# Modulation of a hybrid layer's head: five slices as column sums and three on VectorE become three as rows and five on VectorE, without the filling matmuls

## The chip, the cores and the metric

The kernel runs on the 8 cores of one Trainium2 chip, four on each of two dies. All cores run the same program; the first layer is computed by each of them whole, the second layer each for its own 128 tokens. No core waits for another. The metric is the time of the slowest core in microseconds (us).

## The reference, cut to what matters

```python
c_act = jax.nn.silu(c)                        # c: (1, 1024)
mod = c_act @ w_mod + b_mod                   # w_mod: (1024, 3072)
shift, scale, gate = jnp.split(mod, 3, axis=-1)
h = rmsnorm(x, g_pre) * (1.0 + scale[:, None]) + shift[:, None]     # x: (1, 1024, 1024)
proj = h @ w_in                               # the projections of three mixers
...
x = x + gate[:, None] * rmsnorm(y, g_post)    # then a whole second layer
```

Only shift and scale, the first 2048 columns of `mod`, belong to the part that is changed. Everything in float32; the projections are made as three products of a high and a low part.

## The kernel before

The program has five blocks with a barrier of all engines between them: the head with the projections, then the three mixers and the output of the first layer, then the second layer. The change touches the head, the first part of the first block.

**Loads.** SP issues them in this order: `c`, the first 512 tokens of `x` in four tiles, chunk 0 of `w_in` (`load_weights(sp, 0)`, two loads of 400 KB), the shift and scale columns of `w_mod` (8 MB, five loads of 2, 2, 2, 1 and 1 slices), the last 512 tokens of `x` (2 MB), and chunk 1 of `w_in`. A slice k of `w_mod` is a tile of 128 rows by 2048 columns, 1 MB; row p of it belongs to element `KT*p + k` of `c`, so `mod` is the sum over the eight slices and the 128 rows.

**Tokens.** ScalarE squares and sums the four tiles, VectorE scales them, TensorE transposes them (32 transposes, L282), and ScalarE and VectorE copy the results to `hT` (L381, L520).

**Modulation.** VectorE adds slices 0, 2 and 4, each times its column of `c_act`, into `mod_sum` (L525, L528). TensorE does slices 1, 3, 5, 6 and 7 with `column_sums`: a slice's 128x128 blocks are the stationary operand, one after another, and the column of `c_act` is the moving one, so that 16 matmuls leave 16 columns of 128 sums in PSUM. After slice 5 it sums `mod_sum` over its rows in the same way, against a column of ones. Behind each of the five slices stand eight bfloat16 matmuls of 512 columns whose result nobody reads (`keep_busy`, L287). The last matmul of slice 7 raises `mod_full`. VectorE then adds the six sets of columns (L533), adds the bias (L536, L537), makes `(1 + scale) * g_pre` (L540) and raises `mod_ready`.

**Chunk 0.** VectorE scales `hT` row tile by row tile (L515), ScalarE makes the high parts (L389), VectorE the low ones (L481), and TensorE starts the matmuls of chunk 0 (L340). The high and low parts of the weights of a chunk are made ahead of that: `w_highs(v)` on ScalarE (L395) when the load has landed, `w_lows(v)` on VectorE (L488), which stands behind the sums of the slices in VectorE's order. Each further chunk's weights are loaded when an earlier chunk is done (`unit_full`), so SP's issues of L203 from the third chunk on mark the ends of chunks.

Of the kernel before, what the change touches and what calls it, by code (L numbers as in the profile page):

```python
# [13 lines left out]
ALU = mybir.AluOpType  # L14
ACT = mybir.ActivationFunctionType
AX = mybir.AxisListType
# [4 lines left out]
P = 128  # L21
D = 1024
# [64 lines left out]
def build(nc, a, out):  # L87
# [8 lines left out]
    def sem(name, software_dma=False):  # L96
        handle = nc.alloc_semaphore(name=prefix[-1] + name)
        if not software_dma:
            held.append(handle)
        return handle  # L100
# [28 lines left out]
    def sems(name, n):  # L129
        return [sem(f"{name}{i}") for i in range(n)]  # L130

    with ctx:
# [4 lines left out]
        busy_rows = masks[:, 0:2, :].rearrange("p i n -> p (i n)").bitcast(mybir.dt.bfloat16)  # L137
# [10 lines left out]
        DVE_SLICES, PE_SLICES = (0, 2, 4), (1, 3, 5, 6, 7)  # L148
        SETS = len(PE_SLICES) + 1
# [13 lines left out]
        mod_total = col[:, 208:224]  # L163
# [4 lines left out]
        c_ready, mod_full, mod_ready, a_vec = sem("c_ready"), sem("mod_full"), sem("mod_ready"), sem("a_vec")  # L168
        mod_sums, gate_sums, h_scaled = sem("mod_sums"), sem("gate_sums"), sem("h_scaled")
# [83 lines left out]
        with nc.Block() as block:  # L253
            @block.sync
            def _(sp):
                sp.dma_start(c_col, a["c"].rearrange("b (p k) -> p (b k)", k=KT)).then_inc(c_in, 16)
                for i in range(TT // 2):
                    sp.dma_start(x_tile(i), a["x"][0, P * i:P * (i + 1), :]).then_inc(x_in[i], 16)
                load_weights(sp, 0)
                for n, (k0, k1) in enumerate(MOD_LOADS):  # L260
                    sp.dma_start(w_mod[:, k0:k1, :], w_mod_rows[:, k0:k1, 0:2 * D]).then_inc(wmod_in[n], 16)
                sp.dma_start(x_last[:, :, :], a["x"][0, TH:T, :].rearrange("(i p) n -> p i n", p=P)).then_inc(x_in[TT // 2], 16)
                load_weights(sp, 1)
                sp.wait_ge(hT_full, KT)
                sp.wait_ge(mod_full, 1)
                sp.dma_start(gate_bias[:, :], a["b_mod"][:, 2 * D:3 * D].to_broadcast([P, D])).then_inc(gbias_in, 16)
                for v in range(2, 2 * NC):
                    sp.wait_ge(unit_full, v - 1)
                    load_weights(sp, v)
                    if v < 6:  # L270
                        k = slice(2 * (v - 2), 2 * (v - 1))
                        sp.dma_start(w_gate[:, k, :], w_mod_rows[:, k, 2 * D:3 * D]).then_inc(wgate_in[v - 2], 16)
                sp.wait_ge(ak_ready, 2)
                sp.dma_start(ak[64:P, 1, :], ak[0:64, 0, :]).then_inc(ak_swapped, 16)
                sp.dma_start(ak[0:64, 1, :], ak[64:P, 0, :]).then_inc(ak_swapped, 16)
                sp.wait_ge(ak_swapped, 32)

            @block.tensor
            def _(pe):
# [5 lines left out]
                def keep_busy(bank, count):  # L285
                    for _ in range(count):
                        nc.tensor.matmul(ps[:, bank, :], busy_rows[:, 0:P], busy_rows[:, 0:512], start=True, stop=True)  # L287

                def column_sums(at0, rows, by):
                    for n in range(2 * NT):  # L290
                        mm = nc.tensor.matmul(ps[:, 0, 2 * NT * at0 + n:2 * NT * at0 + n + 1], rows[:, P * n:P * (n + 1)], by,
                                              start=True, stop=True)
                    return mm
# [9 lines left out]
                pe.wait_ge(c_ready, 1)  # L303
                for n, k in enumerate(PE_SLICES):
                    pe.wait_ge(wmod_in[LOAD_OF[k]], 16)
                    mm = column_sums(n, w_mod[:, k, :], c_act[:, k:k + 1])
                    if k == DVE_SLICES[-1] + 1:
                        pe.wait_ge(mod_sums, len(DVE_SLICES))
                        column_sums(SETS - 1, mod_sum, ones[:, 0:1])
                    keep_busy(1, 8)  # L310
                mm.then_inc(mod_full, 1)
# [49 lines left out]
            def _(act):  # L361
# [35 lines left out]
                w_highs(0)  # L397
                h_highs(0)
# [77 lines left out]
            def _(dve):  # L476
# [26 lines left out]
                nc.vector.memset(eps_col, EPS).then_inc(eps_ready, 1)  # L503

                def normed(half):
# [3 lines left out]
                    dve.wait_ge(a_vec, 4 * half + 1)  # L509
# [11 lines left out]
                dve.wait_ge(c_ready, 1)  # L521
                for i, k in enumerate(DVE_SLICES):
# [3 lines left out]
                    else:  # L526
# [3 lines left out]
                w_lows(0)  # L530
                dve.wait_ge(cols_in, 16)
                dve.wait_ge(mod_full, 1)
                nc.vector.tensor_reduce(mod_total, ps[:, 0, 0:2 * NT * SETS].rearrange("p (s n) -> p n s", s=SETS), AX.X,  # L533
                                        ALU.add).then_inc(a_vec, 1)
                dve.wait_ge(a_vec, 2)
                nc.vector.tensor_tensor(scale_col, mod_total[:, NT:2 * NT], mod_cols[:, NT:2 * NT], ALU.add).then_inc(a_vec, 1)  # L536
                nc.vector.tensor_tensor(shift_col, mod_total[:, 0:NT], mod_cols[:, 0:NT], ALU.add).then_inc(a_vec, 1)  # L537
                dve.wait_ge(a_vec, 4)
# [1791 lines left out]
```

## Time and profile before

| | |
|---|---|
| median of 3 runs | 1283.9 us (1278.59 to 1285.2) |
| profiled execution, its own time | 1290.1 us |
| its span, slowest core (core 7) | 1288.3 us |
| spans of all cores | 1273.5 to 1288.3 us; core 0 1276.9, core 1 1282.1 |
| granted TensorE clock, mean of a core | 0.900 (core 7) to 0.919 (core 3) |
| die 0 and die 1, median core | 1277.0 us at 0.916, 1284.1 us at 0.904 |
| PE, DVE, ACT, POOL busy on core 7 | 89%, 51%, 31%, 17% |

The span runs from the first to the last instruction of a core. The granted clock is a share of 2.4 GHz. Times in the trace are of core 7 unless another core is named.

### The profile page before, as it was taken

How to read it: one execution, taken by the hardware profiler on the slowest of the kernel's cores; microseconds unless marked ns; L12 is line 12 of the kernel's file. 1: busy time of each engine (PE TensorE's matmuls, PEld its weight loads, DVE VectorE, ACT ScalarE, POOL GpSimd, SP SyncE). 2: the span in 40 equal slices, each digit the busy share in tenths (PEclk: the TensorE clock that was granted, in tenths of full speed). 3: DMA queues.
4: the chain of work that ended last, by engine and by line, in shares of the span. 5: the costliest groups of instructions: out<-in, count | busy, mean ns of one | idle time of the engine just before them, and what ended most of it. 6: DMA issues, size and time to landing. Idle time of an engine off the chain costs nothing. (4 is left out here: it accounts for less than half of the span.)

```text
span 1288.3 us, 17647 instructions; the slowest of 8 cores (1273.5 to 1288.3 us)
## 1 busy us (share of the span) xinstructions
PE 1142.9 (89%) x7163; PEld 1001.4 (78%) x7163; DVE 654.5 (51%) x1216; ACT 393.5 (31%) x726; POOL 223.9 (17%) x343
## 2 busy tenths in 40 slices
PE   3999999999997948898789994899988799979987
PEld 3778899878995947777577874759868776879987
DVE  2153312234413539998755447269999736114521
ACT  3052222322225546777723222030000124101100
POOL 1000000000000349920015000001888200000000
PEclk9688888999997869999858997989998899889999
DMA  9426323233331000000035005506013460157854
GB/s 284 174 82 166 96 75 90 67 91 91 97 82 22 1 26 1 2 1 1 1 121 176 1 1 202 194 1 248 14 66 136 162 226 1 66 196 266 298 181 154
DMA packets 23072, 133.98 MB, mean 104 GB/s; under 512 B 3952, under 2 KB 4800, under 8 KB 17104
## 3 DMA queue, kind: packets, MB, share of 16 engines
q1 hardware_dynamic: 21008, 128.54, 30.6%
q10 hardware_dynamic: 1760, 4.31, 1.1%
q8 instruction: 57, 0.93, 0.3%
q0 software_dynamic: 224, 0.01, 0.2%
q14 instruction: 23, 0.19, 0.1%
HBM read 131.80 MB, written 0.52 MB: 103 GB/s over the span
## 5 line engine op out<-in xcount | busy, mean ns | idle before, releaser
L488 DVE TENSOR_TENSOR w_in_low<-w_in_ring,w_in_high 128x1024 fp32r<-128x1024 f32 (+2 forms) x52 | 61.4, 1186 | 188.2 <-ACT w_in_high L395 188.2
L335 PE MATMUL ps<-w_in_high,h_split 128*128 128x256 f32 x672 | 148.4, 289 | 0.0
L335 PEld LDWEIGHTS ps<-w_in_high,h_split 128*128 128x128 f32 x672 | 118.7, 201 | 0.0
L1545 PE MATMUL ps<-own_h_T,weight_ring 128*128 128x130 f32 (+1 forms) x704 | 92.0, 295 | 10.9 <-DVEq L2113 10.9
L1545 PEld LDWEIGHTS ps<-own_h_T,weight_ring 128*128 128x128 f32 x704 | 90.8, 201 | 12.1 <-DVEq L2113 11.3
L340 PE MATMUL ps<-h_split,w_in_high 128*128 128x512 f32 (+2 forms) x288 | 85.0, 404 | 1.6 <-DVE h_split L481 1.6
L1545 PE MATMUL ps<-h_T,weight_ring 128*128 128x130 f32 x704 | 80.6, 278 | 3.7 <-DVE h_T L2205 3.7
L1545 PEld LDWEIGHTS ps<-h_T,weight_ring 128*128 128x128 f32 x704 | 80.4, 193 | 4.0 <-DVE h_T L2205 4.0
L395 ACT CAST w_in_high<-w_in_ring 128x1024 fp32r<-128x1024 f32 (+2 forms) x52 | 52.6, 1017 | 100.7 <-DMA w_in_ring<-in_w_in 100.7
L335 PE MATMUL ps<-w_in_high,h_high_first 128*128 128x256 f32 x224 | 68.1, 304 | 0.0
L335 PE MATMUL ps<-w_in_low,h_high_first 128*128 128x256 f32 x224 | 67.6, 302 | 0.0
L340 PEld LDWEIGHTS ps<-h_split,w_in_high 128*128 128x128 f32 (+2 forms) x288 | 54.1, 188 | 16.2 <-issue 1.8
L335 PE MATMUL ps<-w_in_low,h_split 128*128 128x256 f32 x224 | 63.4, 283 | 0.0
L782 POOL CAST ident_bf<-masks 128x128 bf16<-128x128 f32 x1 | 0.3, 290 | 322.9 <-POOLq L253 322.9
L1778 POOL TENSOR_TENSOR conv_T<-conv_T,conv_term 128x130 f32<-128x130 f32 x90 | 49.4, 549 | 7.5
L335 PEld LDWEIGHTS ps<-w_in_high,h_high_first 128*128 128x128 f32 x224 | 48.8, 218 | 0.3 <-issue 0.3
L335 PEld LDWEIGHTS ps<-w_in_low,h_high_first 128*128 128x128 f32 x224 | 48.8, 218 | 0.3 <-issue 0.3
L1162 DVE TENSOR_TENSOR_SCAN stick_a<-masks,stick_b 128x128 f32<-128x128 f32 (+7 forms) x32 | 46.7, 1459 | 1.1
L1747 PE MATMUL ps<-feed_forward_T,weight_ring 128*128 128x128 f32 x352 | 41.0, 281 | 4.9 <-DVE feed_forward_T L2210 4.9
L1747 PEld LDWEIGHTS ps<-feed_forward_T,weight_ring 128*128 128x128 f32 x352 | 40.8, 198 | 5.1 <-DVE feed_forward_T L2210 5.1
L1775 POOL TENSOR_SCALAR conv_term<-gated_u,channel_columns 128x130 f32<-128x130 f32 x90 | 43.1, 479 | 8.8
L1035 PE MATMUL ps<-av_sv,stick_T 128*128 128x64 f32 x288 | 43.4, 306 | 1.3 <-DVE gates L1132 1.3
(407 smaller groups left out, 2477.2 us busy)
## 6 DMA issues: line engine op xcount, KB each, us to landing
weight_ring<-in_win SPq DMA_DIRECT2D x12, 2048.0 KB, 8.7
w_in_ring<-in_w_in SPq DMA_DIRECT2D x44, 512.0 KB, 5.5
weight_ring<-in_up SPq DMA_DIRECT2D x11, 2048.0 KB, 8.4
weight_ring<-in_down SPq DMA_DIRECT2D x8, 1408.0 KB, 7.2
w_mod_shift_scale<-in_w_mod SPq DMA_DIRECT2D x3, 2048.0 KB, 25.1
w_mod_gate<-in_w_mod SPq DMA_DIRECT2D x4, 1024.0 KB, 9.5
w_out<-in_w_out SPq DMA_DIRECT2D x2, 2048.0 KB, 12.2
stream<-in_x SPq DMA_DIRECT2D x1, 4096.0 KB, 30.9
```

Of the source, the lines that this page charges most:

```text
L335: mm = nc.tensor.matmul(ps[:, b + i // 2, WIDE * (i % 2):WIDE * (i % 2 + 1)], h[:, k, P * i:P * (i + 1)], w, start=start, stop=stop)
L340: mm = nc.tensor.matmul(ps[0:width, b + g, :], w[:, first:first + width], h[:, k, :], start=start, stop=stop)
L395: nc.scalar.copy(w_tile(w_parts_in[0], v, k0, k1), w_tile(w_ring, v, k0, k1)).then_inc(wi_high, 1)
L488: nc.vector.tensor_tensor(w_tile(w_parts_in[1], v, k0, k1), w_tile(w_ring, v, k0, k1), w_tile(w_parts_in[0], v, k0, k1).bitcast(F32), ALU. ...
L782: nc.gpsimd.tensor_copy(ident_b[:, :], ident).then_inc(masks_b, 1)
L1035: mm = nc.tensor.matmul(ps[:, 7, SD * h:SD * (h + 1)], sb_T[:, u % 2, s, :], avsv[:, s, P + SD * h:P + SD * (h + 1)], start=(s == 0), stop ...
L1162: nc.vector.tensor_tensor_scan(e[:, ::-1], ones[:, 0:1].to_broadcast([P, w]), b[:, ::-1], 0.0, ALU.mult, ALU.add).then_inc(st_vec, 1)
L1545: mm = nc.tensor.matmul(ps[:, b + j // 2, width * (j % 2):width * (j % 2 + 1)], w[:, k, P * j:P * (j + 1)], x[:, k, first:first + width], ...
L1747: mm = nc.tensor.matmul(ps[:, b, 0:P], w[:, k, :], actT[:, k, :], start=(k == 0), stop=(k == FT - 1))
L1775: nc.gpsimd.tensor_scalar(pool_term[:, :], x_t, w_t, 0.0, ALU.mult, ALU.add).then_inc(pool_step, 1)
L1778: ins = nc.gpsimd.tensor_tensor(y, y, pool_term[:, :], ALU.add)
```

## The change

The slices are divided anew: VectorE adds 0, 2, 3, 5 and 7 into `mod_sum`, TensorE takes 1, 4 and 6. On TensorE the operands change places: the column of `c_act`, repeated four times (`c_rows`), is stationary, and the slice is moving in four pieces of 512 columns; the results are four equal rows in four banks, added up over the slices. `mod_sum` is added last, against four columns of ones. ScalarE and VectorE copy two banks each to `mod_rows`, and 16 transposes turn the rows to columns in bank 0. The filling matmuls, the sum over six sets and the second pass per set go. Chunk 0 of `w_in` is loaded behind the five loads of `w_mod`.

```diff
-        DVE_SLICES, PE_SLICES = (0, 2, 4), (1, 3, 5, 6, 7)
-        SETS = len(PE_SLICES) + 1
+        DVE_SLICES, PE_SLICES = (0, 2, 3, 5, 7), (1, 4, 6)
+        ROWS = 4
+        c_rows = at("c_on_four_rows", 46592, KT, ROWS)
+        mod_rows = at("shift_scale_rows", 46640, 2 * D, parts=ROWS)
...
-                load_weights(sp, 0)
                 for n, (k0, k1) in enumerate(MOD_LOADS):
                     sp.dma_start(w_mod[:, k0:k1, :], w_mod_rows[:, k0:k1, 0:2 * D]).then_inc(wmod_in[n], 16)
+                load_weights(sp, 0)
...
-                def keep_busy(bank, count):
-                    for _ in range(count):
-                        nc.tensor.matmul(ps[:, bank, :], busy_rows[:, 0:P], busy_rows[:, 0:512], start=True, stop=True)
-
-                def column_sums(at0, rows, by):
-                    for n in range(2 * NT):
-                        mm = nc.tensor.matmul(ps[:, 0, 2 * NT * at0 + n:2 * NT * at0 + n + 1], rows[:, P * n:P * (n + 1)], by,
-                                              start=True, stop=True)
-                    return mm
+                def add_to_rows(four, rows, first=False, last=False):
+                    for j in range(4):
+                        mm = nc.tensor.matmul(ps[0:ROWS, 4 + j, :], four, rows[:, 512 * j:512 * (j + 1)], start=first, stop=last)
+                        if last:
+                            mm.then_inc(rows_full, 1)
...
-                pe.wait_ge(c_ready, 1)
+                pe.wait_ge(crep_ready, 1)
                 for n, k in enumerate(PE_SLICES):
                     pe.wait_ge(wmod_in[LOAD_OF[k]], 16)
-                    mm = column_sums(n, w_mod[:, k, :], c_act[:, k:k + 1])
-                    if k == DVE_SLICES[-1] + 1:
-                        pe.wait_ge(mod_sums, len(DVE_SLICES))
-                        column_sums(SETS - 1, mod_sum, ones[:, 0:1])
-                    keep_busy(1, 8)
-                mm.then_inc(mod_full, 1)
+                    add_to_rows(c_rows[:, k, :], w_mod[:, k, :], first=(n == 0))
+                pe.wait_ge(mod_sums, len(DVE_SLICES))
+                add_to_rows(ones[:, 0:ROWS], mod_sum, last=True)
+                for n in range(2 * NT):
+                    j = n // 4
+                    pe.wait_ge(rows_free[j % 2], j // 2 + 1)
+                    tr = nc.tensor.transpose(ps[:, 0, ROWS * n:ROWS * (n + 1)], mod_rows[:, P * n:P * (n + 1)],
+                                             ident[0:ROWS, 0:ROWS])
+                tr.then_inc(mod_full, 1)
...
                 w_highs(0)
+                for j in (0, 2):
+                    act.wait_ge(rows_full, j + 1)
+                    nc.scalar.copy(mod_rows[:, 512 * j:512 * (j + 1)], ps[0:ROWS, 4 + j, :]).then_inc(rows_free[0], 1)
                 h_highs(0)
...
                 nc.vector.memset(eps_col, EPS).then_inc(eps_ready, 1)
+                dve.wait_ge(c_ready, 1)
+                nc.vector.tensor_copy(c_rows[:, :, :], c_act.unsqueeze(2).to_broadcast([P, KT, ROWS])).then_inc(crep_ready, 1)
...
                 w_lows(0)
+                for j in (1, 3):
+                    dve.wait_ge(rows_full, j + 1)
+                    nc.vector.tensor_copy(mod_rows[:, 512 * j:512 * (j + 1)], ps[0:ROWS, 4 + j, :]).then_inc(rows_free[1], 1)
                 dve.wait_ge(cols_in, 16)
                 dve.wait_ge(mod_full, 1)
-                nc.vector.tensor_reduce(mod_total, ps[:, 0, 0:2 * NT * SETS].rearrange("p (s n) -> p n s", s=SETS), AX.X,
-                                        ALU.add).then_inc(a_vec, 1)
-                dve.wait_ge(a_vec, 2)
-                nc.vector.tensor_tensor(scale_col, mod_total[:, NT:2 * NT], mod_cols[:, NT:2 * NT], ALU.add).then_inc(a_vec, 1)
-                nc.vector.tensor_tensor(shift_col, mod_total[:, 0:NT], mod_cols[:, 0:NT], ALU.add).then_inc(a_vec, 1)
+                made_cols = ps[:, 0, 0:2 * NT * ROWS].rearrange("p (n r) -> p n r", r=ROWS)
+                nc.vector.tensor_tensor(scale_col, made_cols[:, NT:2 * NT, 0], mod_cols[:, NT:2 * NT], ALU.add).then_inc(a_vec, 1)
+                nc.vector.tensor_tensor(shift_col, made_cols[:, 0:NT, 0], mod_cols[:, 0:NT], ALU.add).then_inc(a_vec, 1)
```

## Rows read from the trace of the kernel before

**Rows 1.** Chain that ended last: the earliest of its listed pieces (start us, us).

```profile
783.58 13.68 DMA ffn_cols<-in_ffn_cols
```

**Rows 2.** Timeline of the head: start us, us, engine, line, operation, what it waited for.

```profile
27.96 1.27 DVE L525 TENSOR_SCALAR shift_scale_by_row<-w_mod_shift_scale,col 128x2048 f32<-128x2048 f32 x1
...
28.14 5.50 PE L291 MATMUL ps<-col,w_mod_shift_scale 128*128 128x1 f32 x32 [0.83 <-ACT hT L381]
30.45 2.35 DVE L528 SCALAR_TENSOR_TENSOR shift_scale_by_row<-w_mod_shift_scale,col,shift_scale_by_row 128x2048 f32<-128x2048 f32 x1 [1.22 <-DMA w_mod_shift_scale<-in_w_mod]
...
33.50 3.39 PE L287 MATMUL ps<-masks 128*128 128x512 bf16 x8
...
36.16 2.35 DVE L528 SCALAR_TENSOR_TENSOR shift_scale_by_row<-w_mod_shift_scale,col,shift_scale_by_row 128x2048 f32<-128x2048 f32 x1 [3.35 <-DMA w_mod_shift_scale<-in_w_mod]
...
47.37 6.96 PE L291 MATMUL ps<-masks,shift_scale_by_row 128*128 128x1 f32 x32
...
68.30 0.26 DVE L533 TENSOR_REDUCE col<-ps 128x16 f32<-128x96 f32 x1 [27.99 <-PE ps L291]
...
68.59 0.17 DVE L536 TENSOR_TENSOR col<-col 128x8 f32<-128x8 f32 x1
...
71.14 0.68 PE L340 MATMUL ps<-h_high_first,w_in_high 128*100 128x512 f32 x2
```

**Rows 3.** Timeline of SP: two issues; DMA view, the second one's size and us to landing.

```profile
3.20 0.56 SPq L203 DMA_DIRECT2D w_in_ring<-in_w_in  x1
11.44 1.02 SPq L261 DMA_DIRECT2D w_mod_shift_scale<-in_w_mod  x1
w_mod_shift_scale<-in_w_mod SPq DMA_DIRECT2D x1, 1024.0 KB, 31.0
```

**Rows 4.** Stretches: us, length, PE busy (count), granted clock, DMA share, GB/s.

```profile
30.00:36.00 6.00, 6.00 (x24) 0.50 1.00 355
37.00:39.00 2.00, 2.00 (x21) 1.00 1.00 330
77.00:100.00 23.00, 23.00 (x93) 0.81 0.47 127
220.00:240.00 20.00, 20.00 (x154) 0.84 0.26 65
1061.00:1063.00 2.00, 2.00 (x7) 0.50 0.00 0
```

**Rows 5.** Timeline of PE and one line's durations (min/median/max ns), later stages.

```profile
1061.70 3.02 PE L1699 MATMUL ps<-keys_rotated,q_rotated 128*128 128x512 f32 x4
1068.45 1.88 PE L1699 MATMUL ps<-keys_rotated,q_rotated 128*128 128x512 f32 x4
411.76 0.99 PE L762 MATMUL ps<-masks,exp_m_rows 4*128 4x4 f32 x8
L415 ACT ACTIVATE log_i_rows<-ps,col x2: 682/682/683, 84.0 to 254.7; 4x512 f32<-4x512 f32 x2
```

**Rows 6.** Core 0: first matmuls, ends of chunks 0 and 1, a stretch's clock.

```profile
70.46 0.67 PE L340 MATMUL ps<-h_high_first,w_in_high 128*100 128x512 f32 x2
81.80 0.80 SPq L203 DMA_DIRECT2D w_in_ring<-in_w_in  x2
93.00 0.80 SPq L203 DMA_DIRECT2D w_in_ring<-in_w_in  x2
100.00:150.00 50.00, 50.00 (x263) 1.00 0.40 139
```

**Rows 7.** Core 1: first matmuls and the end of chunk 0.

```profile
79.13 1.33 PE L340 MATMUL ps<-h_high_first,w_in_high 128*100 128x512 f32 x2
91.86 0.80 SPq L203 DMA_DIRECT2D w_in_ring<-in_w_in  x2
```

**Rows 8.** Core 7: ends of chunks 0 and 1.

```profile
83.29 0.80 SPq L203 DMA_DIRECT2D w_in_ring<-in_w_in  x2
95.90 0.80 SPq L203 DMA_DIRECT2D w_in_ring<-in_w_in  x2
```

More of the change, by code:

```diff
@@ L136, in build @@
         ident, later, causal, strict, nstrict, ones, swap128, swap64 = (masks[:, i, :] for i in range(8))
-        busy_rows = masks[:, 0:2, :].rearrange("p i n -> p (i n)").bitcast(mybir.dt.bfloat16)
         col = at("col", 1024, 512)
@@ L162, in build @@
         mod_cols = col[:, 304:328]
-        mod_total = col[:, 208:224]
         shift_col, scale_col = (col[:, 336 + NT * i:336 + NT * (i + 1)] for i in range(2))
@@ L168, in build @@
         c_ready, mod_full, mod_ready, a_vec = sem("c_ready"), sem("mod_full"), sem("mod_ready"), sem("a_vec")
+        crep_ready, rows_full, rows_free = sem("crep_ready"), sem("rows_full"), sems("rows_free", 2)
         mod_sums, gate_sums, h_scaled = sem("mod_sums"), sem("gate_sums"), sem("h_scaled")
@@ L508, in normed @@
                     nc.vector.reciprocal(rstd[:, tiles], root[:, tiles]).then_inc(a_vec, 1)
-                    dve.wait_ge(a_vec, 4 * half + 1)
+                    dve.wait_ge(a_vec, 3 * half + 1)
                     for i in range(TT)[tiles]:
@@ L520, in _ @@
                     nc.vector.tensor_copy(hT[:, k, 0:TH], hT_unit(k)).then_inc(hT_free[1], 1)
-                dve.wait_ge(c_ready, 1)
                 for i, k in enumerate(DVE_SLICES):
@@ L530, in _ @@
                 w_lows(0)
+                for j in (1, 3):
+                    dve.wait_ge(rows_full, j + 1)
+                    nc.vector.tensor_copy(mod_rows[:, 512 * j:512 * (j + 1)], ps[0:ROWS, 4 + j, :]).then_inc(rows_free[1], 1)
                 dve.wait_ge(cols_in, 16)
                 dve.wait_ge(mod_full, 1)
-                nc.vector.tensor_reduce(mod_total, ps[:, 0, 0:2 * NT * SETS].rearrange("p (s n) -> p n s", s=SETS), AX.X,
-                                        ALU.add).then_inc(a_vec, 1)
-                dve.wait_ge(a_vec, 2)
-                nc.vector.tensor_tensor(scale_col, mod_total[:, NT:2 * NT], mod_cols[:, NT:2 * NT], ALU.add).then_inc(a_vec, 1)
-                nc.vector.tensor_tensor(shift_col, mod_total[:, 0:NT], mod_cols[:, 0:NT], ALU.add).then_inc(a_vec, 1)
-                dve.wait_ge(a_vec, 4)
+                made_cols = ps[:, 0, 0:2 * NT * ROWS].rearrange("p (n r) -> p n r", r=ROWS)
+                nc.vector.tensor_tensor(scale_col, made_cols[:, NT:2 * NT, 0], mod_cols[:, NT:2 * NT], ALU.add).then_inc(a_vec, 1)
+                nc.vector.tensor_tensor(shift_col, made_cols[:, 0:NT, 0], mod_cols[:, 0:NT], ALU.add).then_inc(a_vec, 1)
+                dve.wait_ge(a_vec, 3)
                 nc.vector.scalar_tensor_tensor(scale_col, scale_col, 1.0, mod_cols[:, 2 * NT:3 * NT], ALU.add,
```

## The prediction, made before the change was run

> **What bounds the kernel now.** I read the page first: PE is busy 89% of the span (the table above), so the kernel is bound by TensorE as a whole; but the piece of the chain that is listed first begins at 783.58, after the barrier ahead of the last block, and says nothing of the head [rows 1]. What the head is worth has to be read there. No core waits for another and each block ends in a barrier, so a head that ends earlier moves everything behind it, unless the clock takes it back.
>
> The timeline of the head comes next. The reader is to see that PE has no gap from 28.14 to 71.14, the first matmul of chunk 0, and that little of it is wanted work: slice 1 takes 5.50 us, eight filling matmuls behind it 3.39, and so on for five slices, with 6.96 for the sum of `mod_sum` between them [rows 2]. VectorE is the witness: when its L533 starts at 68.30 it has waited 27.99 us for PE. The DMA is not late: the last load of `w_mod` is issued at 11.44 and lands 31.0 later, at 42.4 [rows 3]. So 26 us lie between the last byte and L533. PE's own queue sets the end of the head.
>
> The stretches show the clock. While the one-column matmuls run it is 0.50 (1.2 GHz); after eight fillers it is 1.00 (2.4 GHz), then it falls again [rows 4]. In chunk 0 it begins at 1.00 and goes to 0.81 from about 77.
>
> **The change part by part.**
>
> *Loads.* SP issues chunk 0 (800 KB) behind `w_mod`; the first issue of `w_mod` moves to 3.20 [rows 3]. The queue stays full: at 30 to 36 us the DMA share is 1.00 [rows 4]. Two megabytes landed between 30.45 and 36.16, the two waits of VectorE's L528 that the DMA ended: 359 KB per us [rows 2]. 800 KB are 2.2 us, so each slice lands 2.2 us earlier, slices 4 and 5 at 33.9 and slice 7 at 40.2. Chunk 0 now lands where slice 7 did, at 42.4. `x`'s last tokens and chunk 1 keep their place.
>
> *VectorE.* The copy to `c_rows` is one small instruction ahead of work that cannot start before the tokens are there; it costs nothing, and if that cover went it would be some 0.2 us, as L536 [rows 2]. The sums: slice 0 at 28.0 (1.27), then 2, 3, 5 at 2.35 each [rows 2] give 36.3, so VectorE is waiting when slice 7 lands at 40.2, and ends at 42.6.
>
> *TensorE, three slices.* The nearest row of a float32 matmul of 512 moving columns is L1699, two records per instruction; four records take 1.88 with the drain, some 1.72 without, at full clock: 0.86 an instruction, 3.4 a slice [rows 5]. Slice 1 from 28.1 to 31.6, slice 4 from 33.9 to 37.3, slice 6 to 40.8. All end before 42.6, so they are free at full clock. At 0.50 each slice would take 6.9: 28.1, 35.0, 41.9, 48.8; then PE is late by 6.2. I take full speed: slices are dense 512-column streams, like the fillers that lifted the clock [rows 4].
>
> *The last sum.* It starts at 42.6 and takes 3.4 at full clock (46.0), 6.9 at 0.50 (49.5). Before it PE has idled about 2 us. After a wait of 2.6 us in the later stage the clock was 0.50 [rows 4] and four records took 3.02 instead of 1.88, 1.1 us more [rows 5]. I take that: 47.1.
>
> *Copies and transposes.* A 4-row bank costs ScalarE 0.68 (L415) [rows 5]; VectorE's I take as the same, bounds 0.2 (L536) and 1.27 (L525, a wider tile, from SBUF) [rows 2]. Only bank 3's lies behind the last matmul, and the first twelve transposes lie beside it: eight 4x4 transposes take 0.99, about 0.11 apart at 0.50 [rows 5], so sixteen are 1.8 us, and `mod_full` comes at 48.9. If each were to wait out its copy, 0.7 more.
>
> *Weights of chunk 0.* ScalarE's two casts, 1.6 us, stand ahead of its copies and now wait for 42.4: done at about 43.4, when bank 0 is first full. VectorE's `w_lows(0)`, 1.9 us before, ends at about 44.5, and bank 1 is full then. Both are hidden, with some 1.5 us to spare before bank 3; each microsecond that chunk 0 lands later than 44 moves `mod_full` by one.
>
> *VectorE at the end.* L533 goes, 0.29 us up to L536's start [rows 2]. From `mod_full` (68.3) to the first matmul of chunk 0 were 2.84 us [rows 2]; 2.55 now: 51.5 instead of 71.14, a gain of 19.6.
>
> *Without fillers.* Ahead of chunk 0 now stand transposes of four columns and a wait of 2.5 us, so it starts at 0.50. Core 1 shows the price: it started cold, its first pair of matmuls took 1.33 instead of core 0's 0.67, and its chunk 0 took 12.73 us against core 0's 11.34 [rows 6, 7]. That is 1.4 us, given back. If the clock is up all the same, nothing.
>
> **The sum.** 19.6 - 1.4 = 18.2 us off the profiled execution: 1288.3 becomes a span of 1270.1, its own 1290.1 becomes 1271.9. That execution lay 6.2 above the median of the runs, 1283.9; I put the gain to the median: 1265.7, say 1266. The other cores gain too, core 1 most (79.13 to about 51), so none of them replaces core 7 at its old time.
>
> A rule speaks of the later clock. Core 7 ran at 0.81 from 77 on while core 0 ran at 1.00 [rows 4, 6]; core 7's chunk 1 took 12.61 us, core 0's 11.20 [rows 6, 8]. The Trainium skill (TensorE: Matmul & The Clock Gate, "What's actually happening") puts the 13/16 clock down to a peak-current limit of a die that sets in 5 to 20 us after a third core begins dense matmuls. By that rule die 0 would have been at 0.81 as well; it was not, so the trace agrees for one die only.
>
> **Rivals.**
>
> 1. *The row matmuls run at half clock.* With four stationary columns the array does little, and the transposes ahead may leave the clock down. For it: 0.50 under the one-column stream [rows 4]. Against: those stream one column, these 512. Slices end at 48.8, the sum at 55.7, transposes at 57.4, chunk 0 at 60.0: a gain of 11.1, less 1.4, so 1274.
>
> 2. *Both dies fall to 0.81.* Core starts lay apart before (70.46 on core 0, 79.13 on core 1) [rows 6, 7]; now the DMA sets them and all start within some 2 us, on die 0 as on die 1. The 0.81 costs 1.41 us per 11.20 [rows 6, 8], 12.6%; over the 150 us that it lasted on core 7, from 77 until between 220 and 240 [rows 4], that is 17 us for the cores of die 0. Core 1, at 1282.1, gains 27 in the head, loses 17 and ends at about 1272, 2 above core 7's 1270. The median lay 4.4 below core 7's span, so 1268. By the skill's rule above this is what should happen.
>
> 3. *The 0.81 stretch is lighter.* The stretch on die 1 does not come, or is shorter: up to 17 us more gain for it. Core 0, at 1276.9 less 18.2, is then the slowest: a span of 1258.7, 4.4 less as a median, 1254; a shorter stretch gives up to 1261.
>
> 4. *Chunk 0's weights are late.* If its load is served beside the 2 MB of `x` behind it, it lands up to 5.7 us later (2 MB at the rate above), 48.1; with cast and `w_lows` `mod_full` is at some 52, 3 us later: 1269.
>
> 5. *Slower.* One mechanism: the die's 0.81 clock, entered 20 us sooner, does not end at about 230 us but holds on through the mixers. At 12.6% the head's 18 us are used up after some 145 us more of dense work, which is the point from which it decides; held over 230 us more it costs 29: 1295. For it: the level is granted, not chosen, and differs between dies under equal work. Against: the later work is thinner than the projections.
>
> **How the numbers follow.** Forecast as worked out (1262 to 1270 by its own bounds: full clock everywhere gives 1262.5, the half-clock last sum 1268, core scatter the rest): 0.52. Rival 1: 0.12. Rival 2: 0.12. Rival 3: 0.10. Rival 4: 0.06. Rival 5: 0.04. The last 0.04 are for a time within 0.5% (6.4 us, about what a measurement of this kernel can tell from no change), a mixture of 1 and a shortened 5. The range from 1257 to 1275 holds cases 1, 2, 4, the forecast and half of rival 3. Faster 0.92, same 0.04, slower 0.04.
>
> **What would show it.** Right: L291 and L287 gone; twelve row matmuls that end before the last sum of VectorE; that one ends at 42 to 43, right after the last load; PE's sum and transposes done by 47 to 51; first L340 at 50 to 54; the first microseconds of chunk 0 at 0.50. The end of chunk 0 at about 64 to 66 instead of 83.29. Wrong: matmuls of the rows 1.7 us apart (rival 1); L395 of chunk 0 later than 44 (rival 4); a gain in the head that is not there in the span (clock). The prediction fails above all if the clock of the 300 us behind the head is not the same as before.

## The result and the profile after

| | before | after |
|---|---|---|
| median of all runs | 1284.55 us (6 runs) | 1272.8 us (6 runs) |
| profiled execution | 1290.1 us | 1273.22 us |
| span of the slowest core | 1288.3 us (core 7) | 1271.4 us (core 0) |
| spans of all cores | 1273.5 to 1288.3 us | 1245.8 to 1271.4 us |
| first matmul of chunk 0, mean of 8 cores (least, most) | 71.85 us (66.16, 79.13) | 49.79 us (48.64, 53.15) |
| end of chunk 0, mean of 8 cores | 83.78 us | 62.81 us |

The ratio of after to before, runs disturbed by the slower state of a die left out on both sides, is 0.9854, 95% interval 0.9815 to 0.9892. Before at 1283.9 this is 1265.2 us (1260 to 1270); the forecast was 1266. Run again later, the changed kernel had a ratio of 0.9798 (0.9762 to 0.9833). The two agree at the edge of their intervals.

The head is the place to look first. The timeline of the kernel after, core 0, from the last copies of the transposed tokens to chunk 0:

```profile
26.05 1.28 DVE L529 TENSOR_SCALAR shift_scale_by_row<-w_mod_shift_scale,col 128x2048 f32<-128x2048 f32 x1
26.24 3.59 PE L288 MATMUL ps<-w_mod_shift_scale,c_on_four_rows 128*4 128x512 f32 x8 [0.83 <-ACT hT L381]
27.44 4.81 DVE L532 SCALAR_TENSOR_TENSOR shift_scale_by_row<-w_mod_shift_scale,col,shift_scale_by_row 128x2048 f32<-128x2048 f32 x2
33.24 2.35 DVE L532 SCALAR_TENSOR_TENSOR shift_scale_by_row<-w_mod_shift_scale,col,shift_scale_by_row 128x2048 f32<-128x2048 f32 x1 [0.99 <-DMA w_mod_shift_scale<-in_w_mod]
33.26 8.73 PE L288 MATMUL ps<-w_mod_shift_scale,c_on_four_rows 128*4 128x512 f32 x16 [3.43 <-DMA w_mod_shift_scale<-in_w_mod]
39.68 2.35 DVE L532 SCALAR_TENSOR_TENSOR shift_scale_by_row<-w_mod_shift_scale,col,shift_scale_by_row 128x2048 f32<-128x2048 f32 x1 [4.09 <-DMA w_mod_shift_scale<-in_w_mod]
...
42.00 0.86 ACT L395 CAST w_in_high<-w_in_ring 128x800 fp32r<-128x800 f32 x1 [0.22 <-DMA w_in_ring<-in_w_in]
42.08 3.60 PE L288 MATMUL ps<-shift_scale_by_row,masks 128*4 128x512 f32 x8
43.14 0.57 ACT L400 COPY shift_scale_rows<-ps 4x512 f32<-4x512 f32 x1 [0.28 <-PE ps L288]
...
45.61 1.25 PE L309 MATMUL ps<-masks,shift_scale_rows 4*128 4x4 f32 x16
45.72 0.68 DVE L537 COPY shift_scale_rows<-ps 4x512 f32<-4x512 f32 x1 [1.04 <-PE ps L288]
...
46.97 0.17 DVE L541 TENSOR_TENSOR col<-ps,col 128x8 f32<-128x8 f32 x1 [0.57 <-PE ps L309]
...
49.51 0.67 PE L340 MATMUL ps<-h_high_first,w_in_high 128*100 128x512 f32 x2 [2.65 <-DVE h_split L484]
```

Read against [rows 2]: PE no longer runs through from the tokens to chunk 0. It waits 3.43 us for the load of slices 4 and 5, and the brackets on VectorE now name the DMA: 4.09 us for slice 7. That slice lands at 39.65, by the DMA view (issued at 6.95):

```profile
w_mod_shift_scale<-in_w_mod SPq DMA_DIRECT2D x1, 1024.0 KB, 32.7
```

Between this landing and `mod_full` lie 7.3 us, where 26 us lay before. The clock of the same core, PE alone, in the columns of [rows 4]:

```profile
26.00:30.00 4.00, 3.59 (x8) 1.00 0.98 322
33.00:37.00 4.00, 3.75 (x6) 0.61 1.01 340
37.00:41.00 4.00, 4.00 (x11) 0.96 0.95 279
42.00:45.50 3.50, 3.42 (x8) 1.00 0.99 341
49.50:51.00 1.50, 1.49 (x7) 0.98 0.61 246
51.00:54.00 3.00, 3.00 (x9) 0.50 0.10 38
```

Slice 1 and the last sum ran at 1.00. The pair of slices 4 and 6, after the wait of 3.43 us, began at 0.50 and took 8.73 us in place of two times 3.4. Cores 4, 6 and 7 did the same after waits of 2.81 to 3.75 us. On cores 1, 2, 3 and 5 the wait was 2.01 to 2.26 us, the pair took 7.03 at full clock, and PE then waited for VectorE's last sum. Core 1, and the sum of core 2, the only one that lost the clock there:

```profile
33.36 7.03 PE L288 MATMUL ps<-w_mod_shift_scale,c_on_four_rows 128*4 128x512 f32 x16 [2.01 <-DMA w_mod_shift_scale<-in_w_mod]
42.20 3.60 PE L288 MATMUL ps<-shift_scale_by_row,masks 128*4 128x512 f32 x8 [1.82 <-DVE shift_scale_by_row L532]
...
44.09 5.23 PE L288 MATMUL ps<-shift_scale_by_row,masks 128*4 128x512 f32 x8 [2.58 <-DVE shift_scale_by_row L532]
```

On core 0 chunk 0 began at 1.00 and was thrown to 0.50 after 1.4 us of work. It ended at 62.41, and chunk 1 at 73.61 (core 0's own issues of SP, against 81.80 and 93.00 in [rows 6]):

```profile
62.41 0.80 SPq L204 DMA_DIRECT2D w_in_ring<-in_w_in  x2
...
73.61 0.81 SPq L204 DMA_DIRECT2D w_in_ring<-in_w_in  x2
```

Behind the head the clock decides which core is the slowest. Two stretches of PE of core 0 of the kernel after:

```profile
80.00:200.00 120.00, 120.00 (x844) 1.00 0.43 111
230.00:340.00 110.00, 110.00 (x643) 0.81 0.34 87
```

and the second of them on core 7 of the same execution:

```profile
230.00:340.00 110.00, 110.00 (x758) 1.00 0.29 100
```

The stretch at 0.81 that cores 4 to 7 had from 77 on before [rows 4] is gone from there. Another one, of the same length, sits on cores 0 and 1 from about 210 to 369. Their first block ends at 371, the first block of cores 3 to 7 at 352 to 354. Cores 2 to 7 stayed at 1.00 in both stretches.

### The profile page after: what moved, and what is told of

Read it like the earlier page. It is cut to its first block and busy times, and to the rows that moved or that the text cites. A ratio compares the mean times of both kernels' runs of the same rounds, so it can differ in the third digit from the quotient of the medians.

```text
span 1271.4 us, 17286 instructions; the slowest of 8 cores (1245.8 to 1271.4 us)
## 1 busy us (share of the span) xinstructions
PE 1120.4 (88%) x6979; PEld 973.3 (77%) x6979; DVE 661.7 (52%) x1220; ACT 394.8 (31%) x728; POOL 224.1 (18%) x343
## 5 line engine op out<-in xcount | busy, mean ns | idle before, releaser
L335 PE MATMUL ps<-w_in_high,h_split 128*128 128x256 f32 x672 | 153.1, 297 | 0.0
L335 PEld LDWEIGHTS ps<-w_in_high,h_split 128*128 128x128 f32 x672 | 122.3, 211 | 0.0
L340 PE MATMUL ps<-h_split,w_in_high 128*128 128x512 f32 (+2 forms) x288 | 88.5, 419 | 1.6 <-DVE h_split L484 1.6
L340 PEld LDWEIGHTS ps<-h_split,w_in_high 128*128 128x128 f32 (+2 forms) x288 | 57.1, 198 | 16.9 <-issue 1.8
L335 PE MATMUL ps<-w_in_low,h_split 128*128 128x256 f32 x224 | 68.1, 304 | 0.0
L335 PE MATMUL ps<-w_in_high,h_high_first 128*128 128x256 f32 x224 | 63.8, 285 | 0.0
L335 PE MATMUL ps<-w_in_low,h_high_first 128*128 128x256 f32 x224 | 63.4, 283 | 0.0
L335 PEld LDWEIGHTS ps<-w_in_low,h_split 128*128 128x128 f32 x224 | 49.3, 220 | 0.0
L335 PEld LDWEIGHTS ps<-w_in_low,h_high_first 128*128 128x128 f32 x224 | 43.0, 192 | 0.2 <-issue 0.2
```

The lines of the kernel that those rows point to most:

```text
L335: mm = nc.tensor.matmul(ps[:, b + i // 2, WIDE * (i % 2):WIDE * (i % 2 + 1)], h[:, k, P * i:P * (i + 1)], w, start=start, stop=stop)
L340: mm = nc.tensor.matmul(ps[0:width, b + g, :], w[:, first:first + width], h[:, k, :], start=start, stop=stop)
```

## The experiments

The numbers of the head in this section are means over the eight cores of a profile. Two profiles of the changed kernel itself differ by 1.1 us in the first matmul of chunk 0 (49.79 and 48.66), so about 1 us is what such a mean can tell. Cold means at a granted clock of 0.50, warm at 1.00.

| kernel | end of VectorE's sums | first matmul of chunk 0 | chunk 0 takes | end of chunk 0 | ratio to before (95%) |
|---|---|---|---|---|---|
| before | 38.08 | 71.85 | 11.93 | 83.78 | 1 |
| e1 before, no fillers | 37.93 | 68.84 | 13.12 | 81.95 | 0.9993 (0.9953 to 1.0032) |
| e2 before, loads moved | 35.86 | 73.10 | 11.87 | 84.96 | 1.0016 (0.9987 to 1.0045) |
| e9 columns, new division | 42.51 | 56.91 | 13.38 | 70.28 | 0.9897 (0.976 to 1.0034) |
| e4 rows, old division | 35.23 | 51.48 | 12.91 | 64.38 | none |
| e3 after, chunk 0 first | 44.60 | 52.37 | 13.36 | 65.73 | 0.983 (0.9801 to 0.9859) |
| after | 42.05 | 49.79 | 13.02 | 62.81 | 0.9854 (0.9815 to 0.9892) |
| e5 after, again | 41.12 | 48.66 | 13.07 | 61.73 | 0.9798 (0.9762 to 0.9833) |
| e6 after, warm start | 41.83 | 49.35 | 11.36 | 60.71 | 0.9794 (0.9739 to 0.985) |
| e7 after, 19 us late | 41.82 | 68.25 | 11.48 | 79.73 | 0.9966 (0.9923 to 1.0009) |
| e8 halves and warm start | 41.68 | 48.36 | 11.36 | 59.73 | 0.9783 (0.9742 to 0.9825) |
| e10 six slices | 35.78 | 44.71 | 13.56 | 58.27 | 0.9745 (0.9643 to 0.9848) |

**e1: the fillers alone.**

```diff
-                    keep_busy(1, 8)
```

> The kernel before with its five groups of eight filling matmuls taken out, nothing else. My theory: fillers took time themselves (5 x 3.4 us) but lifted the clock for the slice behind them, so without them all six passes of 16 one-column matmuls run at 0.50 and take 6.9 us each: from 28.1 the last would end at 69.5 against 68.3 before, chunk 0 would start about 1 us later and cold (1.4 us more). Time within 0.3% of before. Rival (the fillers were the waste that the change removed): the head ends 17 us sooner, at about 51, and the time falls by 1.3%.

The ratio is 0.9993: no change. The head ended 3.0 us sooner in the mean, chunk 0 took 1.2 more. The timeline of core 7 of this run shows six passes of 32 records without a gap:

```profile
27.46 17.03 PE L291 MATMUL ps<-col,w_mod_shift_scale 128*128 128x1 f32 x96 [0.83 <-ACT hT L380]
44.35 6.97 PE L291 MATMUL ps<-masks,shift_scale_by_row 128*128 128x1 f32 x32
51.18 13.79 PE L291 MATMUL ps<-col,w_mod_shift_scale 128*128 128x1 f32 x64
```

6.9 us each, as at 0.50, but for the first, which began at 1.00. In the kernel before, four groups of fillers (13.3 us on core 7) lay ahead of `mod_full`, and the four passes behind them took 3.8 to 4.0 us each instead of 6.9: about 12 us bought for 13. The idea held, that they paid for themselves and no more, but I had put the head without them a microsecond later, and it was 3 sooner. The 3 come mostly from cores 1 and 3 of the kernel before. On core 1 no group lifted the clock:

```profile
32.36 6.83 PE L291 MATMUL ps<-col,w_mod_shift_scale 128*128 128x1 f32 x32
39.05 3.57 PE L287 MATMUL ps<-masks 128*128 128x512 bf16 x8
42.41 6.83 PE L291 MATMUL ps<-col,w_mod_shift_scale 128*128 128x1 f32 x32
```

It paid for fillers and slow passes, and that is why its chunk 0 began at 79.13 [rows 7]. On core 3 two groups of four did so, and its chunk 0 began at 77.24.

**e2: the order of the loads alone**, in the kernel before.

```diff
-                load_weights(sp, 0)
                 for n, (k0, k1) in enumerate(MOD_LOADS):
                     sp.dma_start(w_mod[:, k0:k1, :], w_mod_rows[:, k0:k1, 0:2 * D]).then_inc(wmod_in[n], 16)
+                load_weights(sp, 0)
```

> The kernel before with chunk 0 of w_in loaded behind w_mod, nothing else. My theory: PE works without a gap from 28.1 in the head, so earlier slices change nothing; mod_full stays at 67 to 69 and the time within 0.3% of before. Rival (the loads set the head): mod_full 2.2 us earlier.

VectorE's sums end 2.2 us sooner, 35.86 against 38.08, and nothing follows from it: chunk 0's first matmul is at 73.10, within the scatter that the fillers make (66.17 to 82.55 over the cores), and the ratio is 1.0016. `mod_full` was not at 67 to 69 on every core, as I had put it, but between 63 and 80; the rival's 2.2 us sooner is not there in the mean.

**e3: the order of the loads taken back**, in the changed kernel; the diff of e2 the other way round.

> The changed kernel with chunk 0 of w_in loaded ahead of w_mod again. My theory: the head now ends by the last slice of w_mod, so the slice lands about 2.2 us later and so do the end of VectorE's sums, the transposes and chunk 0's first matmul (51.7 instead of 49.5). In the time of the kernel that is 0.2%, less than it can tell. Rival (PE bounds the new head as well): less than 0.7 us later.

VectorE's sums end 2.6 to 3.5 us later than in the two profiles of the changed kernel, and chunk 0's first matmul comes 2.6 to 3.7 us later, by a forecast of 2.2. The same move that was worth nothing before is worth its whole 800 KB now. In the time, 0.983 cannot be told from the changed kernel.

**e4: rows with the old division.**

```diff
-        DVE_SLICES, PE_SLICES = (0, 2, 3, 5, 7), (1, 4, 6)
+        DVE_SLICES, PE_SLICES = (0, 2, 4), (1, 3, 5, 6, 7)
```

> The changed kernel with the old division, slices 0, 2, 4 on VectorE and 1, 3, 5, 6, 7 on TensorE as rows. My theory: the row form does nearly all of it, and PE has room for five slices at 3.4 us each: slice 7 lands at about 39.7, is done at about 43.5, the sum of mod_sum at 47, the first matmul of chunk 0 at about 51 instead of 49.5. Rival (the division matters, because row matmuls beside waits run at half clock): 5 and more us later than in the changed kernel.

Chunk 0 starts at 51.48, 1.7 and 2.8 us later than in the changed kernel's profiles; the forecast was 1.5. Core 4:

```profile
25.80 17.33 PE L288 MATMUL ps<-w_mod_shift_scale,c_on_four_rows 128*4 128x512 f32 x40 [0.83 <-ACT hT L381]
42.96 3.60 PE L288 MATMUL ps<-shift_scale_by_row,masks 128*4 128x512 f32 x8
```

Five slices in 17.33 us are 3.47 each: the price taken from L1699 [rows 5], on four stationary columns. Its runs were too few for a ratio; the profiled execution took 1276.16 us, with a stretch at 0.81 in the projections of cores 0, 1, 6 and 7 and another in the last block of cores 2 and 3.

**e9: columns with the new division**, the new order of loads and no fillers.

```diff
-        DVE_SLICES, PE_SLICES = (0, 2, 4), (1, 3, 5, 6, 7)
+        DVE_SLICES, PE_SLICES = (0, 2, 3, 5, 7), (1, 4, 6)
...
-                    mm = column_sums(n, w_mod[:, k, :], c_act[:, k:k + 1])
-                    if k == DVE_SLICES[-1] + 1:
-                        pe.wait_ge(mod_sums, len(DVE_SLICES))
-                        column_sums(SETS - 1, mod_sum, ones[:, 0:1])
-                    keep_busy(1, 8)
-                mm.then_inc(mod_full, 1)
+                    column_sums(n, w_mod[:, k, :], c_act[:, k:k + 1])
+                pe.wait_ge(mod_sums, len(DVE_SLICES))
+                column_sums(SETS - 1, mod_sum, ones[:, 0:1]).then_inc(mod_full, 1)
```

> The kernel before with the new division (0, 2, 3, 5, 7 on VectorE; 1, 4, 6 on TensorE), the new order of loads and no fillers, but still with column sums on TensorE. My theory: the old form, 6.9 us a slice at 0.50, is what makes PE late. Slice 1 from 27 to about 33, 4 to about 41, 6 to about 48, the sum of mod_sum to about 55, so the first matmul of chunk 0 at about 58: 8 us later than in the changed kernel, 14 sooner than before. Rival (the division is what counts, and the form hardly): within 2 us of the changed kernel's 49 to 50.

Chunk 0 starts at 56.91, 15 us sooner than before and 7 to 8 later than in the changed kernel. Core 3, and then core 0:

```profile
28.34 19.26 PE L291 MATMUL ps<-col,w_mod_shift_scale 128*128 128x1 f32 x96 [0.83 <-ACT hT L378]
47.45 6.96 PE L291 MATMUL ps<-masks,shift_scale_by_row 128*128 128x1 f32 x32
...
25.84 3.70 PE L291 MATMUL ps<-col,w_mod_shift_scale 128*128 128x1 f32 x32 [0.83 <-ACT hT L378]
32.10 13.81 PE L291 MATMUL ps<-col,w_mod_shift_scale 128*128 128x1 f32 x64 [2.56 <-DMA w_mod_shift_scale<-in_w_mod]
45.78 6.96 PE L291 MATMUL ps<-masks,shift_scale_by_row 128*128 128x1 f32 x32
```

Core 0 shows what the two forms cost at the same clock. Slice 1 as columns took 3.70 us, and the clock from 26 to 29 was 1.00; as rows a slice takes 3.47 to 3.60. At full clock they cost nearly the same. What the row form gives is the clock: five slices and the sum in a row stayed at 1.00 (e4), while the column form fell to 0.50 and took 6.9 a slice.

So the parts don't add up. Of the 22 us by which chunk 0 starts sooner, the new division with the loads, and without fillers, gives 15 by itself (e9), and the row form with the loads, and without fillers, gives 20 by itself (e4). In e4, from slice 1 on, PE waited for no load on any core, and in e9 five cores waited 2.1 to 3.2 us ahead of slice 4 but none behind it: PE's own work still set the end. Only with both is PE's work short enough for the last slice's load to set it. The ratio, 0.9897, has an interval that reaches over 1 and tells nothing alone.

**e10: a quarter of the slices less.** Slices 6 and 7 are neither loaded nor added, so shift and scale lack their part.

```diff
-        DVE_SLICES, PE_SLICES = (0, 2, 3, 5, 7), (1, 4, 6)
-        MOD_LOADS = ((0, 2), (2, 4), (4, 6), (6, 7), (7, 8))
+        DVE_SLICES, PE_SLICES = (0, 2, 3, 5), (1, 4)
+        MOD_LOADS = ((0, 2), (2, 4), (4, 6))
```

> The changed kernel without slices 6 and 7: neither loaded nor added, so shift and scale lack a quarter of their sum; 2 MB fewer are loaded. My theory: the changed head ends by its last load, so without the last 2 MB (5.8 us at the rate seen) its end comes 5 to 6.5 us sooner, the first matmul of chunk 0 at 43 to 45, and the time 0.4% under the changed kernel's. Rival (TensorE's or VectorE's work bounds it, three row slices and five sums): the work left is shorter by one slice on each, so 3.4 us on TensorE or 4.7 on VectorE; or (the copies, transposes and the tokens' chain) no sooner at all.

VectorE's sums end 5.3 and 6.3 us sooner than in the two profiles of the changed kernel, as the load does. Chunk 0 starts 4.0 and 5.1 sooner. Between them comes PE. Core 3:

```profile
34.33 5.29 PE L288 MATMUL ps<-w_mod_shift_scale,c_on_four_rows 128*4 128x512 f32 x8 [3.27 <-DMA w_mod_shift_scale<-in_w_mod]
...
39.46 3.60 PE L288 MATMUL ps<-shift_scale_by_row,masks 128*4 128x512 f32 x8
```

VectorE was done at 36.7; PE came to the sum at 39.46, since slice 4 had begun cold. So it was on cores 3, 5 and 6 (5.29 us); on the others slice 4 took 3.60, and PE still had no gap before the sum. So the loads do bound the changed head, and PE's slices stand right behind them. The 5 to 6.5 us that I had put for chunk 0's start were missed, and the rivals' 3.4 and 4.7 us lie close to what it shows. This run alone does not shut them out; VectorE's wait for the load in the timeline of the result does. The ratio, 0.9745, has an interval too wide to tell a further 0.4%.

**e5: the changed kernel again**, beside the three that follow.

> The changed kernel once more, beside the others of this call. My theory: 1.4% under before, the first matmul of chunk 0 at 49 to 53 on all cores, and a stretch at 0.81 that falls on some die or none, at another place than in the first profile. Rival (the change itself keeps the stretch away from the first 200 us): no core at 0.81 before 200 us in this and the other runs with a short head.

The ratio is 0.9798, chunk 0 starts at 47.56 to 50.44. No core is at 0.81 in the projections.

**e6: ten fillers ahead of chunk 0.**

```diff
                 tr.then_inc(mod_full, 1)
+                keep_busy(1, 10)
                 pe.wait_ge(mod_ready, 1)
```

> The changed kernel with ten filling matmuls of 512 bfloat16 columns (2.2 us at full clock) between the last transpose and chunk 0, in the 2.5 us in which PE waits for VectorE. My theory: they keep the clock at 1.00, chunk 0 takes 11.4 us instead of 12.9 and each later piece comes 1.5 us sooner; 0.1% of the time. Rival (the clock falls during chunk 0 for another reason, or the fillers run at half clock and stand in chunk 0's way): chunk 0 starts up to 2 us later and ends no sooner.

Chunk 0 takes 11.36 us in place of 13.02 and 13.07, and starts no later. The clock of core 0 in the stretch in which the changed kernel's had been at 0.50:

```profile
51.00:54.00 3.00, 3.00 (x15) 1.00 0.03 11
```

15 records begin where 9 did. 1.7 us is 0.13%, less than the time can show: 0.9794 beside 0.9798.

**e7: the head's gain given back.** A hundred fillers ahead of chunk 0, at full clock.

```diff
                 tr.then_inc(mod_full, 1)
+                keep_busy(1, 100)
                 pe.wait_ge(mod_ready, 1)
```

> The changed kernel with a hundred filling matmuls ahead of chunk 0: 21.6 us at full clock, of which PE would have waited 2.5, so chunk 0 starts 19 us later than in the changed kernel, at about 68.5, near where it started before the change, and warm. My theory: what the head gains or loses goes to the end one for one, so the time is that of the kernel before within 0.5%. Rival (the head's gain is worth less, since the die's 0.81 stretch gives or takes it back; or the gain came from a shift of that stretch): the time stays nearer to that of the changed kernel.

Chunk 0 ends 18.0 us later than in e5 (79.73 against 61.73), 1.4% of before's 1283.9. The ratio rises from 0.9798 to 0.9966, by 1.7%, with intervals of 0.4% each. The first block ends 18.0 us later too (370.3 against 352.3 in the mean of the cores). So the head's microseconds go to the end about one for one, and none of the gain is needed from a better clock behind it. No core of this profile was at 0.81 in the projections either.

**e8: three additions at once.**

```diff
+                    if n == 0:
+                        keep_busy(1, 12)
...
-                pe.wait_ge(mod_sums, len(DVE_SLICES))
-                add_to_rows(ones[:, 0:ROWS], mod_sum, last=True)
+                for g in range(2):
+                    pe.wait_ge(mod_sums, len(DVE_SLICES) + g)
+                    add_to_rows(ones[:, 0:ROWS], mod_sum, last=True, banks=(2 * g, 2 * g + 1))
...
+                keep_busy(1, 10)
                 pe.wait_ge(mod_ready, 1)
...
+                        for edge in ((0, 2 * D),) if k != DVE_SLICES[-1] else ((0, D), (D, 2 * D)):
```

> The changed kernel with three additions: twelve filling matmuls between slices 1 and 4 (the 3.4 us in which PE waits for the load), VectorE's last slice in two halves of 1024 columns so that PE adds the first half while VectorE makes the second, and ten filling matmuls ahead of chunk 0. My theory: slices 4 and 6 run at full clock and end at about 40.3, the sum starts 1.2 us sooner and ends at 44.4 instead of 45.6, chunk 0 starts 1.2 us sooner and runs at full clock: its end comes 2.7 us sooner, 0.2%. Rival (the two halves cost VectorE more than they give, or the fillers hold up slice 4): no sooner than the changed kernel.

Chunk 0 ends at 59.73: 2.0 us sooner than in e5, 3.1 sooner than in the first profile of the changed kernel, 1.0 sooner than in e6. The fillers kept the pair of slices 4 and 6 at full clock, but the halves gave less than 1.2 us: the sum began 1.6 us behind the landing of slice 7 in the mean of the cores, against 2.45 in the changed kernel, so 0.8 sooner. On six of eight cores it began right behind the pair, without a wait, so PE itself came last there. Core 0 is one of them, and shows a second, smaller loss:

```profile
33.31 7.03 PE L293 MATMUL ps<-w_mod_shift_scale,c_on_four_rows 128*4 128x512 f32 x16
...
40.18 3.60 PE L293 MATMUL ps<-shift_scale_by_row,masks 128*4 128x512 f32 x8
...
41.72 0.86 ACT L404 CAST w_in_high<-w_in_ring 128x800 fp32r<-128x800 f32 x1 [0.47 <-DMA w_in_ring<-in_w_in]
...
42.49 1.05 ACT L409 COPY shift_scale_rows<-ps 4x512 f32<-4x512 f32 x2
...
43.52 1.27 DVE L548 COPY shift_scale_rows<-ps 4x512 f32<-4x512 f32 x2
43.71 1.54 PE L317 MATMUL ps<-masks,shift_scale_rows 4*128 4x4 f32 x16
```

The first bank is full at about 41.1, but ScalarE's copy stands behind the cast of chunk 0's weights, which land only then, and VectorE's copy stands behind `w_lows(0)`, which waits for that cast. The transposes take 1.54 us in place of 1.25. That is the fourth rival of the prediction: it was not the case in the changed kernel, and with the sum two microseconds sooner it costs 0.3 us on three of the eight cores. This is the fastest complete version by its head; its ratio of 0.9783 cannot be told from e5's.

**The stretches at 0.81 in the projections, over all profiles.** Each lowers the clock of two or four cores for about 160 us and makes their first block end 16 to 19 us later.

| profile | cores at 0.81 | from, to | behind the first matmul of chunk 0 |
|---|---|---|---|
| before | 4 to 7 | 76 to 237 | 6 |
| after | 0 and 1 | 210 to 369 | 160 |
| e1 (late head) | 6 and 7 | 228 to 388 | 160 |
| e4 | 0, 1, 6 and 7 | 211 to 371 | 160 |
| e9 | 4 and 5 | 217 to 377 | 160 |
| e2, e7 (late head); e3, e5, e6, e8, e10 (early head) | none | | |

In the projections the place is one of two, the same in the program whenever the head ends. The projections are made for two halves of the tokens, and a stretch begins some 6 us into the first half or some 5 into the second. On core 0 of the kernel after, the second half begins behind PE's only gap since chunk 0:

```profile
204.64 0.67 PE L340 MATMUL ps<-h_split,w_in_high 128*100 128x512 f32 x2 [1.59 <-DVE h_split L484]
```

and the clock falls behind it:

```profile
206.00:208.00 2.00, 2.00 (x11) 1.00 0.63 172
208.00:210.00 2.00, 2.00 (x10) 0.94 0.04 8
210.00:212.00 2.00, 2.00 (x9) 0.81 0.00 0
```

Whether a stretch comes is not decided by the head alone: it came with an early and with a late one, and stayed away with both. The place in the first half was taken once, in one of four profiles with a late head and in none of eight with an early one, too few to say that the head has no part in it; so the rival of e5, that the change keeps a stretch out of the first 200 us, is not shut out. What decides it stays open.

Nor are the projections the only place. In the last block cores 2 and 3 of e4 and cores 6 and 7 of e8 and of e10 ran at 0.81; in e8 and e10 the six other cores did the same work at 1.00. Cores 6 and 0 of e8:

```profile
1140.00:1180.00 40.00, 40.00 (x302) 0.81 0.74 245
1140.00:1180.00 40.00, 40.00 (x360) 1.00 0.79 293
```

The last block of these cores took 530 to 534 us, that of the other cores of these three profiles 504 to 512.

## Why the prediction was right or wrong, step by step

**PE's queue sets the head, the loads don't.** Shown by e2: 2.2 us sooner for VectorE, nothing for chunk 0.

**Loads 2.2 us sooner.** Slice 7 was put at 40.2 and landed at 39.65. Taking the move back costs 2.6 us and more (e3).

**VectorE's sums end at 42.6.** 42.03 on core 0.

**A row slice takes 3.4 us at full clock.** 3.59 with the drain for slice 1, 3.47 for five in a row (e4). The rival of a clock held at 0.50 by matmuls of four stationary columns did not come.

**Slices 4 and 6 at full clock.** This step missed on four cores of eight. On core 0 the wait was 3.43 us where 2.3 was put (31.6 to 33.9), for the tokens' chain ended 1.9 us sooner than on core 7 before and the load only 0.7, and behind it the clock was 0.50: 8.73 us in place of 6.9. It cost next to nothing, as they ended at 42.0, when VectorE's sum was just done. The cover was less than 0.1 us wide, not 1.8. On cores 1, 2, 3 and 5 the step came as put. The prediction charged a cold start for a wait of 2 us ahead of the last sum and none for one of 2.3 us ahead of slice 4; its reason for full clock, the dense stream, says nothing of the wait.

**The last sum takes 4.5 us, with 1.1 for a cold start.** Mis-sized: 3.60 on seven cores. On cores 0, 4, 6 and 7 the late pair left PE no wait before it: there the cold start was paid a step sooner, where it was hidden. On cores 1, 3 and 5 PE did wait, 1.5 to 1.8 us, and the clock was 1.00 all the same. Only on core 2, after 2.58 us, was the start cold, and it cost 1.6 us (5.23); core 2 began chunk 0 last, at 53.15.

**The weights of chunk 0, at 42.4 and hidden.** The second half landed at 42.0 on core 0, and ScalarE's first copy started 0.28 us after its cast, when the bank was full.

**Transposes 1.8 us.** 1.25 at full clock (the 1.8 was from a row at 0.50); `mod_full` at 46.95 where 48.9 was put.

**From `mod_full` to chunk 0, 2.55 us.** 2.56. The first matmul at 49.51 and the forecast of 51.5 differ by the terms above: VectorE's end 0.6, the sum 0.9, the transposes 0.5. So the sign of right, 50 to 54, was just missed by seven of eight cores.

**A cold chunk 0, 1.4 us.** 1.7, by e6. On core 0 it began at 1.00 and fell inside chunk 0, a little otherwise than put; on core 3 it was at 0.50 from its first matmuls (1.15 us for the pair, 0.67 on core 0). Chunk 0 ended at 62.81 in the mean, sooner than the 64 to 66 of the signs.

**The sum.** 18.2 us was forecast; chunk 0 ended 21.0 us sooner in the mean of the cores, and the ratio at 1283.9 makes 18.7 (14 to 24). An interval that wide does not tell 18.2 from 21.0. e7 shows that what the head gives goes through to the end. What the forecast had not seen is that the profiled difference of 16.9 us in the spans compares two different accidents: core 7 with its stretch at 0.81 before, and core 0 with another after. I had assumed that the stretch stays on die 1. It did not; it left all of die 1 and came to two cores of die 0. The prediction had named just this, another clock in the 300 us behind the head, as the way in which it would fail above all. It came, and the number held. By the first blocks, which end at SP's first issue of the next: core 7's ended 38.3 us sooner (391.65, then 353.34), 20.5 for the head and 18 for the stretch that it lost; core 0's ended 1.3 sooner (372.40, then 371.08), 19.4 for the head less 18 for the stretch that it got. Behind the first block the same work took 887 to 905 us on the cores before and 894 to 905 after, so a core's span can shift by more than ten us for reasons that the head has no part in. The slowest core's gain came out as forecast because a stretch fell on some core in both profiles. That much of the agreement is luck.

**The skill's rule of the third core.** The prediction weighed what the Trainium skill (TensorE: Matmul & The Clock Gate; the rule stands under "Seeing it yourself") says of a limit on a die's peak current. After the change all eight cores began dense matmuls between 48.64 and 53.15, and all eight stayed at 1.00 in the 120 us from 80 on. By that rule both dies should have been at 0.81 by about 70. The trace does not agree, and with it falls the second rival.

**The other rivals.** The third, a lighter stretch, came half: away from die 1, but not from the chip. The fourth stood 0.3 us off and is seen in e8, at a cost of 0.3 us. The fifth, a longer stretch, appears in no profile.

## What to carry to other kernels

When an engine has no gap in a stage, ask which of its instructions are wanted, and at what clock they run. A matrix times a vector cost TensorE about the same in both forms at full clock, 3.70 us a slice with the matrix stationary (e9) and 3.47 to 3.60 with the vector stationary. But without filling matmuls the first form fell to 0.50 and cost 6.9 (e1, e9), while five slices in a row in the second form kept their clock (e4). Two remedies for one overloaded queue need not add up: together they can bring the next bound, here the loads, into view, and a move of a load that is worth nothing before may be worth its whole size after. Price the wait ahead of each step and the step together, and by the same rule at every step. A cold start may be hidden where it is paid, and it may fall on some cores and not on others.

## What the runs showed of the hardware

- Groups of eight filling matmuls at 0.50 (3.4 us) lifted the clock for the pass behind them every time on six cores of the kernel before (3.7 to 4.0 us a pass), twice of four on core 3 and never on core 1 (6.83 a pass). Chunk 0 began between 66.16 and 79.13. Without them (e1) the cores lie within 5.0 us.
- At 1.00 a pass of 16 one-column float32 matmuls (32 records) took 3.70 us (e9, core 0, slice 1), at 0.50 6.9; four float32 matmuls of 512 columns (8 records) took 3.47 at 1.00 (e4).
- In the kernel after, waits of 2.01 to 2.26 us ahead of slices 4 and 6 left the clock at 1.00 (7.03 us for the pair) and waits of 2.81 to 3.75 us put it at 0.50 (8.73). The length of the wait alone does not settle it: one of 2.83 us left it at 1.00 in e6 (core 6), and one of 1.99 us ahead of the sum made it cold in e7 (core 0, 5.29 in place of 3.60).
- A hundred filling matmuls took 21.76 us on core 3 (e7), so they ran at full clock throughout, and no 0.81 came behind them.
- A stretch at 0.81 can hold two cores of a die and leave the others at 1.00 (cores 0 and 1 of the kernel after, not 2 and 3). In the projections it began 5 to 6 us behind the start of one of the two halves, and in all five profiles that have one it lasted 158 to 161 us, until that half was nearly done. In the last block it held cores 2 and 3 of e4 and cores 6 and 7 of e8 and of e10.
